# Two opening chunks ahead of the bias products, squares summed by token, and three smaller moves in a two-block layer kernel

### What does this kernel compute?

```python
# block 1: proj = rms_norm(x, norm_attn) @ w_in ; four kinds of attention with a bias rel_bias[t5_bucket(dist)]
#          h = x + group_normed(attentions) @ w_out ; h = h + mlp(rms_norm(h, norm_mlp))
# block 2:
def hybrid_layer(h, mem, ...):
    q, k, v, g, xb, yb = split(rms_norm(h, mix_norm_g) @ w_in)
    ret = silu(g) * head_group_norm(chunkwise_retention(rotary(q), rotary(k), v), ret_gn_g)
    h = h + concatenate([ret, rg_lru_group(xb, yb, ...)]) @ w_out        # the output product
    h = h + memory_cross_attention(rms_norm(h, ...), rms_norm(mem, ...), ...)   # ends in @ w_xo
    return h + peer_ffn(rms_norm(h, ...), ...)                            # 128 gathered experts for a token
```

### Which lines change?

- TensorE: two dense chunks first, then the bias products in two parts, one after the second chunk and one inside the third, as products of a 98-row operand (high and low part of the table stacked) in F32R. The row sums follow the second part.
- Squares: x is loaded a second time with tokens on partitions (2 MB); ScalarE squares it with a running sum, two instructions of 2048 columns, and scales the identity by the sums. GpSimd's 15 additions of this stage and ScalarE's 16 squares go.
- The four reloads of x ahead of `w_out` are issued by GpSimd in place of ScalarE.
- `three` takes each bank at that chunk's first product. At retention head 6 VectorE makes the next `wl` between the mean and the reciprocal; at head 7 ScalarE does a one-column Sqrt behind the Sigmoid.

```diff
 def three(hi, lo, where, gate, last):
-    b = [bank_of() for c in range(3)]
+    b = []
...
             j, k = first + 3 * part + c, 8 * part + k8
+            if k == 0:
+                b.append(bank_of())
...
-biases()
-for _ in chunks3(1, x1h, x1l, split_ready, "w_in"):
+for _ in chunks3(2, x1h, x1l, split_ready, "w_in"):
     pass
-for _ in chunks3(4, x1h, x1l, split_ready, "w_in", None, "attn"):
+biases(0)
+def bias_and_sums():
+    biases(1)
+    row_sums("attn")
+for _ in chunks3(1, x1h, x1l, split_ready, "w_in", None, bias_and_sums):
+    pass
+for _ in chunks3(2, x1h, x1l, split_ready, "w_in"):
     pass
...
 def biases(t):
+    if t == 0:
+        te.matmul(banks[3][0:16, :], rel_r[:, :], ohr_r, start=True, stop=True).then_inc(brow_mm, 1)
     for c in range(15):
         a, o = 256 + 128 * t - 16 * c - 31, (t * 15 + c) * 16
-        mm = te.matmul(banks[4][:, o:o + 16], oh[:, a:a + 128], rel[:, :], start=True, stop=True)
+        mm = te.matmul(banks[4][:, o:o + 16], oh_r[:, a:a + 128], rel_r[:, :], start=True, stop=True)
...
 # ScalarE
+def token_squares(t):
+    on.wait_ge(tokens_in, 16)
+    act(xtok[:, t, :], xtok[:, t, :], ACT.Square, accum_out=msq[:, t:t + 1]).then_inc(a_seq, seq.one())
+    on.wait_ge(a_seq, seq.n)
+    act(dmsq[:, t, :], ident, ACT.Copy, scale=msq[:, t:t + 1]).then_inc(tokens_in, 1)
...
-on.wait_ge(half_spent, SPENT["mem"])
-for q in range(4):
-    sc.dma_start(hT[:, 4 * q:4 * q + 4, :], A["xT"][:, 4 * q:4 * q + 4, :]).then_inc(h_back[q], 16)
...
 # GpSimd
-sum_squares("attn")
...
+on.wait_ge(half_spent, SPENT["mem"])
+for q in range(4):
+    gp.dma_start(hT[:, 4 * q:4 * q + 4, :], A["xT"][:, 4 * q:4 * q + 4, :]).then_inc(h_back[q], 16)
...
 # VectorE
-    on.wait_ge(sqd, k + 1)
     lower_of("w_in", k, hT, x1h, x1l, G("norm_attn", k))
...
-    r = root_of(f"ret{h}", banks[7], T, 128, 1e-5)
+    r = root_of(f"ret{h}", banks[7], T, 128, 1e-5, lower_ahead if h == 6 else None)
...
 # SyncE, behind the third weight load
+    sy.dma_start(xtok, A["x"]).then_inc(tokens_in, 16)
```

More of the change, by code:

```diff
@@ L139 @@
 WRITTEN = {name: (at, n) for name, (_, at, n) in NORMS.items()}
-SQUARES = {"attn": 0, "mlp": 16, "mix": 32, "xattn": 64, "ffn": 80}
-SUMMED = {"attn": 15, "mlp": 30, "mix": 60, "xattn": 75, "ffn": 90}
+SQUARES = {"attn": 0, "mlp": 0, "mix": 16, "xattn": 48, "ffn": 64}
+SUMMED = {"attn": 0, "mlp": 15, "mix": 45, "xattn": 60, "ffn": 75}
 FACTORS = {name: i for i, name in enumerate(SQUARES)}
@@ L244, in program @@
         parts.close()
+        sb("below_onehot", [P, 15872], scope=parts)
+        oh_r, ohr_r = (sb(name, [98, 512], F32R, parts)[:, :] for name in ("onehot_r", "rows_r"))
+        parts.close()
         area = sb("area", [P, 22528], scope=first)
@@ L258, in program @@
         mq, mk = ar(8, T), ar(8, T)
+        xtok = area[:, mla_at:mla_at + 4096].rearrange("p (a b) -> p a b", a=2)
         foxv = ar(2, 512)
@@ L266, in program @@
         cqm = [C("room", 1024).rearrange("p (a b) -> p a b", a=4), sb("cqm1", [P, 4, T], scope=first)[:, :, :]]
-        ohr, brow = flat(bias)[0:34, 4096:4608], flat(bias)[:, 4608:5120]
-        oh = flat(bias)[0:34, 5120:5632]
+        ohr, brow = flat(bias)[0:98, 4096:4608], flat(bias)[:, 4608:5120]
+        oh = flat(bias)[0:98, 5120:5632]
         memT = area[:, mla_at:mla_at + 4096].rearrange("p (a b) -> p a b", a=16)
         PcT = area[0:16, fox_at:fox_at + 2048].rearrange("p (a b) -> p a b", a=8)
-        rel = sb("rel", [34, 16], scope=first)
+        rel, rel_r = sb("rel", [98, 16], scope=first), sb("rel_r", [98, 16], F32R, scope=first)
         w2p = sb("w2p", [P, 160], scope=first)
@@ L280, in program @@
         kcmp, vcmp = sb("kcmp", [P, 15], scope=first), sb("vcmp", [16, 128], scope=first)
+        msq, dmsq = sb("msq", [P, 2], scope=first), sb("dmsq", [P, 2, P], scope=first)
         hk = sb("hk", [64, 2, 30], scope=first)
@@ L364, in program @@
         gains_in, ones_in, cst_in, rel_in = sem("gains_in"), sem("ones_in"), sem("cst_in"), sem("rel_in")
-        small_in, fcol, ohr_in, brow_out, onehot_in = (sem("small_in"), sem("fcol"), sem("ohr_in"), sem("brow_out"),
-                                                         sem("onehot_in"))
+        small_in, fcol, ohr_in, brow_out, tokens_in = (sem("small_in"), sem("fcol"), sem("ohr_in"), sem("brow_out"),
+                                                         sem("tokens_in"))
         mem_in, bias_in, decay_in, gates_in = sem("mem_in"), sem("bias_in"), sem("decay_in"), sem("gates_in")
@@ L509, in row_sums @@
                 on.wait_ge(ones_in, 16)
+                if stage == "attn":
+                    on.wait_ge(tokens_in, 18)
+                    factors.one()
+                    for t in range(2):
+                        mm = te.matmul(banks[5][:, t * P:(t + 1) * P], ones, dmsq[:, t, :], start=True, stop=True)
+                    mm.then_inc(sums_mm, 1)
+                    return
                 on.wait_ge(acc_in, SUMMED[stage])
@@ L569, in chunks3 @@
                             if c == 0 and mid:
-                                row_sums(mid)
+                                row_sums(mid) if isinstance(mid, str) else mid()
                             yield
@@ L639, in projections, with biases @@
                     yield from rows3(m1h, m1l, "mem")
[L642 to L650, removed]
-                        mm = te.matmul(banks[4][:, o:o + 16], oh[:, a:a + 128], rel[:, :], start=True, stop=True)
-                mm.then_inc(cb_mm, 1)
+            def biases(t):
+                on.wait_ge(rel_in, 18)
+                on.wait_ge(ohr_in, 34)
+                if t == 0:
+                    te.matmul(banks[3][0:16, :], rel_r[:, :], ohr_r, start=True, stop=True).then_inc(brow_mm, 1)
+                for c in range(15):
+                    a, o = 256 + 128 * t - 16 * c - 31, (t * 15 + c) * 16
+                    mm = te.matmul(banks[4][:, o:o + 16], oh_r[:, a:a + 128], rel_r[:, :], start=True, stop=True)
+                if t == 1:
+                    mm.then_inc(cb_mm, 1)
             rotation = Count()
@@ L1459, in recurrences @@
                     act(sg, g2[:, h, :], ACT.Sigmoid).then_inc(silu_in, 1)
+                    if h == 7:
+                        act(stat[0][:, 0:1], ones[:, 0:1], ACT.Sqrt)
                     yield
@@ L1584, in scalar @@
             sc.dma_start(rel[:, :], A["rel"]).then_inc(rel_in, 16)
-            sc.dma_start(ohr, A["ohr"]).then_inc(ohr_in, 16)
-            sc.dma_start(oh, A["cst"][0:34, CC["oh"]:CC["oh"] + 512]).then_inc(onehot_in, 16)
+            sc.dma_start(cst[:, 0:256], A["cst"][:, 0:256]).then_inc(ones_in, 16)
             on.wait_ge(gains_in, 16)
@@ L1591, in scalar @@
                 if k == 3:
+                    sc.dma_start(ohr, A["ohr"]).then_inc(ohr_in, 16)
+                    sc.dma_start(oh, A["cst"][0:98, CC["oh"]:CC["oh"] + 512]).then_inc(ohr_in, 16)
                     sc.dma_start(cst[:, 256:CC["room"]], A["cst"][:, 256:CC["room"]]).then_inc(cst_in, 16)
@@ L1594, in scalar, with one_hots @@
                     upper()
-            for _ in chunks3(range(1)):
-                pass
-            for _ in chunks3(range(1, 5), None, None, lambda: root_rd(rd, 1)):
+            def one_hots():
+                on.wait_ge(rel_in, 16)
+                act(rel_r[:, :], rel[:, :], ACT.Copy).then_inc(rel_in, 1)
+                on.wait_ge(ohr_in, 32)
+                act(ohr_r, ohr, ACT.Copy).then_inc(ohr_in, 1)
+                act(oh_r, oh, ACT.Copy).then_inc(ohr_in, 1)
+            def token_squares(t):
+                on.wait_ge(tokens_in, 16)
+                on.wait_ge(ones_in, 16)
+                act(xtok[:, t, :], xtok[:, t, :], ACT.Square, accum_out=msq[:, t:t + 1]).then_inc(a_seq, seq.one())
+                on.wait_ge(a_seq, seq.n)
+                act(dmsq[:, t, :], ident, ACT.Copy, scale=msq[:, t:t + 1]).then_inc(tokens_in, 1)
+            for step, _ in enumerate(chunks3(range(2))):
+                if step == 0:
+                    one_hots()
+                if step in (2, 4):
+                    token_squares(step // 2 - 1)
+            for _ in chunks3(range(2, 5), None, None, lambda: root_rd(rd, 1)):
                 pass
             weave(mixers(), projections(), 1.6)
-            on.wait_ge(half_spent, SPENT["mem"])
-            for q in range(4):
-                sc.dma_start(hT[:, 4 * q:4 * q + 4, :], A["xT"][:, 4 * q:4 * q + 4, :]).then_inc(h_back[q], 16)
             for _ in chunks3(range(16), behind("w_out", "mlp", uh, lambda n: G("norm_mlp", n), xh_in)):
@@ L1656, in own, with root_of @@
                 ins.then_inc(v_seq, seq.one())
-            def root_of(name, bank, width, count, eps):
+            def root_of(name, bank, width, count, eps, between=None):
                 i = ROOTS[name]
@@ L1662, in root_of @@
                 ve.tensor_scalar(r, bank[:, 0:width], 1.0 / count, eps, ALU.mult, ALU.add).then_inc(mean, 1)
+                if between:
+                    between()
```

(27 more changed lines are left out.)

### What did one profiled run look like?

One profiled execution on the slowest core, in us unless ns is written; L12 is line 12 of the kernel. 1 busy time (PEld: TensorE's weight loads), 2 busy tenths in 40 slices (PEclk: granted clock), 3 DMA queues, 4 the chain that ended last, 5 costly groups with the idle time before them and its releaser, 6 DMA issues.

```text
span 3304.7 us, 43323 instructions
## 1 busy us (share of the span) xinstructions
PE 3030.5 (92%) x17852; PEld 2369.6 (72%) x17852; DVE 1929.5 (58%) x2900; ACT 1282.4 (39%) x2364; POOL 360.7 (11%) x368
## 2 busy tenths in 40 slices
PE   8999999999999999999999999889888877777777
PEld 8889879999999999989989997444444333232332
DVE  6567665555555555676765454555555655555554
ACT  4555554444434345565544342222222222222222
POOL 1000000000000001100000012222212222222221
PEclk9999999999999999999999999999999989999999
DMA  7554446555555555544455448999999999999998
GB/s 216 191 198 150 157 141 221 186 180 182 188 179 182 188 179 195 194 166 153 153 180 203 141 154 362 431 430 430 431 430 431 430 425 431 431 431 431 431 431 361
DMA packets 94832, 910.78 MB, mean 276 GB/s; under 512 B 10464, under 2 KB 14952, under 8 KB 19756
## 3 DMA queue, kind: packets, MB, share of 16 engines
q0 software_dynamic: 38320, 541.61, 38.5%
q1 hardware_dynamic: 48672, 344.41, 30.0%
q10 hardware_dynamic: 7644, 21.99, 2.2%
HBM read 898.53 MB, written 9.45 MB: 275 GB/s over the span
## 4 chain that ended last, share of the span: by engine, by line
PE 66%; DMA 22%; DVE 7%; ACT 4%; issue 1%; ACTq 0%; POOL 0%; DVEq 0%; POOLq 0%
PE sums L561 15%; PE sums L563 15%; PE sums L562 15%; DMA area<-in_uv,cst 12%; PE sums L1042 9%; DMA ringx<-in_uv,cst 8%; DMA ring<-in_uv,cst 2%; PE sums L999 2%; DVE area L2337 2%; PE sums L623 1%; DVE wl L1725 1%; PE sums L625 1%; PE sums L624 1%; ACT cst L1088 1%; DVE ringx L2337 1%
## 5 line engine op out<-in xcount | busy, mean ns | idle before, releaser
L1725 DVE TENSOR_TENSOR wl<-ring,wh 128x1024 fp32r<-128x1024 f32 x612 | 749.9, 1230 | 583.8 <-ACT wh L1088 582.3
L1088 ACT ACTIVATE wh<-ring 128x1024 fp32r<-128x1024 f32 x612 | 643.5, 1054 | 456.3 <-PE sums L563 401.3
L1088 ACT ACTIVATE cst<-cst 128x1 f32<-128x1 f32 (+2 forms) x787 | 234.8, 299 | 913.6 <-DVE cst L2337 852.2
L1042 PE MATMUL sums<-area,cst 128*128 128x512 f32 x1032 | 477.2, 609 | 96.4 <-ACT cst L1088 96.3
L2337 DVE CUSTOM_DVE_ANT_0 area<-area 128x2048 f32<-128x2048 f32 x129 | 295.6, 2292 | 269.4 <-DMA area<-in_uv,cst 269.4
L1042 PEld LDWEIGHTS sums<-area,cst 128*128 128x128 f32 x1032 | 192.4, 193 | 360.7 <-issue 198.5
L561 PE MATMUL sums<-normed,wh 128*128 128x256 f32 x1440 | 407.2, 283 | 1.2 <-DVE wl L1725 1.2
L563 PE MATMUL sums<-normed,wl 128*128 128x256 f32 x1440 | 406.7, 282 | 0.0
L1042 PE MATMUL sums<-ringx,cst 128*128 128x512 f32 x680 | 323.8, 622 | 90.0 <-ACT cst L1088 90.0
L1042 PEld LDWEIGHTS sums<-ringx,cst 128*128 128x128 f32 x680 | 128.8, 196 | 272.7 <-ACT cst L1088 138.3
L2337 DVE CUSTOM_DVE_ANT_0 ringx<-ringx,area 128x2048 f32<-128x2048 f32 x86 | 197.1, 2291 | 184.5 <-DMA ringx<-in_uv,cst 184.5
(11 more groups left out here) (361 smaller groups left out, 5597.1 us busy)
## 6 DMA issues: line engine op xcount, KB each, us to landing
ring<-in_w_in_a SPq DMA_DIRECT2D x66, 1024.0 KB, 4.9
ring<-in_w_up SPq DMA_DIRECT2D x64, 1024.0 KB, 4.9
ring<-in_w_down SPq DMA_DIRECT2D x64, 1024.0 KB, 4.9
ring<-in_w_out SPq DMA_DIRECT2D x32, 1024.0 KB, 5.0
ring<-in_w_in_b SPq DMA_DIRECT2D x16, 1024.0 KB, 4.9
ring<-in_w_xk SPq DMA_DIRECT2D x16, 1024.0 KB, 5.3
ring<-in_w_xv SPq DMA_DIRECT2D x16, 1024.0 KB, 5.1
ring<-in_w_xq SPq DMA_DIRECT2D x16, 1024.0 KB, 5.0
```

What stands on the lines that cost most here:

```text
L1042: mm = te.matmul(sums[t][:, 512 * i:512 * i + 512], diag[:, n % 2, :], v[:, 512 * i:512 * i + 512], start=False, stop=n % 128 == 127)
L1088: return sc.activation(out, in_, f, **kw)
L1725: ve.tensor_tensor(wl[:, j % 3, :], ring[:, load % 3, j % 2 * 1024:j % 2 * 1024 + 1024], wh[:, j % 3, :], ALU.subtract).then_inc(lo_in, 1)
```

### What were the times without the change?

| | us |
|---|---|
| median of three runs | 3311.97 (3306.01 to 3312.02) |
| the profiled execution, its own time | 3307.08 |
| its span | 3304.7 |
| PE busy | 3030.5 (92%) |
| DVE busy | 1929.5 (58%) |
| ACT busy | 1282.4 (39%) |
| POOL busy | 360.7 (11%) |

### What happened to the run time?

The edit hardly moved the run time (-0.24%).

| | before | after |
|---|---|---|
| median, us | 3311.68 (10 runs, 3305.99 to 3312.35) | 3301.08 (10 runs, 3300.15 to 3301.69) |
| ratio, 95% interval | | 0.9976 [0.9968, 0.9984] |
| span of the profiled execution, us | 3304.7 | 3298.4 |

The ratio puts the change at about 8 us, and its interval at 5 to 11 us; the medians lie 10.6 us apart. The runs of before lie in a band of 6 us here (8 us, 3303.7 to 3311.9, in the 49 further runs taken beside the experiments), those of after in 1.5 us. The profiled execution of before is one of its faster ones, so the two traces differ by 6.3 us only.

What follows compares the result with a forecast made beforehand. TensorE's late dense start, with VectorE as late, was taken to bound the opening; opening 1.5, output product 1.5 to 2 and second product with reloads 0.7 made about 4 us off 3312: 3308 us, likeliest 3301 to 3313.

Steps and rivals of the forecast that it cites:

- Opening, size: Opening, dense chunks first: 1.5 us gained, a guess between -1 and 4.
- the term that was too small: Opening: second dense chunk ends near 32.4 us instead of 37.6, behind VectorE's x1l; 5 us gained.
- The bias products: Opening, now inside dense work: 30 at 0.08 to 0.12 us and one wide one cost about 3 us.
- the wait for a bank: Opening, before the fourth chunk: root and 1.75 us reciprocal must fit behind a 2.8 us half chunk; costs perhaps 0.5 us.
- the way to a slower kernel: Opening: TensorE at half rate through second chunk, extra 2 MB delaying one-hot loads and ScalarE's halves; 3316 us, slower 0.08.
- Output product: Retention head 6, where TensorE idles 3.4 us in 30: earlier low half and single banks return 1.5 to 2 us.
- Second such product and reloads: The second output product and GpSimd's reloads of x: perhaps 0.7 us gained together.
- Expert stage: Expert stage, after all the changes: should only shift in time.

Runs made afterwards that it cites:

- the product alone: Kernel before with banks taken singly, low half between mean and reciprocal at head 6, early root at head 7: 3304.82 us, ratio 0.9990.

### Why the forecast had the direction and half of the size

The forecast was about 4 us off 3312, so 3308 us, likeliest within 3301 to 3313, with a chance of 0.30 for more than 0.2% off. Measured were 3301.1 us and 0.24% (interval 0.16 to 0.32%): the direction is right, and the time lies at the very end of the range.

The main cause of the measured 8 us is the later parts of the change, not the opening that it is named for. With the two-block kernel's reloads, single banks and earlier low half alone, the time fell by 6.3 us (ratio 0.9981 [0.9972, 0.9990]); with the opening alone (dense chunks first, bias products between them, squares by token) by 2 us (0.9994 [0.9985, 1.0003]); on the same chip the slowest of 11 runs of the one (3303.8 us) is below the fastest of 11 of the other (3304.7). Within the later parts the output product is the larger: alone 3.3 us (0.9990 [0.9981, 0.9999]); the reloads alone 0.7 us (0.9998 [0.9989, 1.0007]). These two add up to 4.0 us and not to 6.3; with intervals of 3 us to either side the runs do not tell the two sums apart.

- **Opening, size.** The forecast was 1.5 us gained, between -1 and 4. The trace has 1.9 us at 258 us, and the opening alone measured 2 us, not told from zero. The sum came out, but by luck: of its terms one was too small by 5.4 us, and 4.2 us of losses were left out.
- **Opening, the term that was too small.** The forecast let VectorE's work on the low part of x end at 26.0 us as before and so the second chunk at 32.4. It ended at 27.05, because each piece of that work (128x256) takes 480 ns and no longer 947. The step that failed took VectorE's durations as its own. They had been lengthened by GpSimd's additions, which the change removes: with 15 such additions put back, feeding nothing, the median was 830 ns again. The Trainium skill, page "SBUF — State Buffer", section "SBUF: two separate sides", says that a VectorE instruction with two SBUF inputs and a GpSimd instruction that reads SBUF share a port pair which one of them holds for its whole length; these traces agree, with 947 and 830 ns beside the additions against 480 ns without.
- **Opening, the term that was left out.** The lead of 11.0 us at the second chunk's end (before, it ended at 38.0) shrank to 2.3 at the fourth chunk's start (41.5 against 43.7 us). The bias products took 3.6 us of it (forecast 3), the row sums 0.5, the wait for a bank 0.4 (forecast 0.5). The rest was not in the sum: 2.5 us of waiting for a weight half that ScalarE made only behind the 2 MB token copy, and about 1.7 us of half clock behind that wait. The forecast had named the 2 MB, together with a second chunk at half rate, as the way to a slower kernel. The 2 MB did hold up ScalarE's halves; the half rate came in the third chunk instead, for 3.4 us, and together they cost less than the gain. With the squares later in ScalarE's order this wait was gone and the kernel no faster (3302.4 us), since the next weight half landed late and TensorE waited 2.60 us for a bank.
- **Output product.** The forecast was 1.5 to 2 us from making a low half earlier and taking banks singly. In the traces the wait of 2.59 us became 0.55 us, worth 1.5 us right behind it in all five traces with this change and 1.0 to 1.5 us by the end of the retention heads. The mechanism held, at the lower end of its size.
- **Second such product and reloads.** The forecast was 0.7 us together. The traces show 0.9 us at the second product (the cross-attention's; between 1882 and 1925 us, in all five traces that have it) and 1.3 to 1.9 us at the reloads, where 3.10 us of DMA issue stood ahead of two rounded halves on ScalarE. By the traces this term was sized too small by a factor of three or more; the time of the reloads alone (0.7 us) is too uncertain to confirm it.
- **What one trace could not show.** The forecast priced TensorE's waits at their length. In two of three traces with the old output product the clock fell to 1.2 GHz for 3.4 us behind the 2.6 us wait, worth 1.4 to 1.5 us; in five with the new one it did not fall there. In two of these it fell at the next wait, of 2.3 to 2.4 us, but cost 0.5 us at most, since TensorE came later to a wait of 1.2 us that follows and had none there. The trace that the forecast rested on is the one without the fall, from an execution at 3307 us in a band up to 3312. The Trainium skill, page "TensorE: Matmul & The Clock Gate", section "HAM oscillation — how this bites in real kernels", tells of waits for a DMA behind which TensorE's next work starts at half rate. These traces agree for a wait for VectorE: the clock had fallen 0.4 us before the wait of 2.6 us ended in the one, and fell 1.1 us after its end in the other, with products of 0.41 us where they took 0.28. That this fall makes the whole band of 8 us is not shown: no trace of an execution at 3312 us was taken, and the product alone keeps a band of 6 us. The granted clock of the 49 further runs of before says that falls somewhere have a part in the band: its mean is 0.991 in the 16 fastest (3305.5 us on average) and 0.989 in the 16 slowest (3310.5 us). It does not say where, and every trace also has 12 to 16 falls in the expert stage.
- **Expert stage.** The forecast let it only shift. After took about 1 us longer in it than before, so that a lead of 7.4 us at 1953 us was 6.3 us in the span. The cause is open; with the later parts alone the stage gave back 0.3 us.

The two profiles mislead by themselves in one more place: 2.8 of their 6.3 us come from a fall of the clock at 465 us in before (6.8 us long), which no part of the change touches. It occurs in five of eight traces, for 3.4 or 6.8 us.

### What carries over to other kernels?

Before taking an engine's durations as fixed, see what ran beside it: a change that removes another engine's work can halve them. A short wait of TensorE in a dense stage costs more than its length when the clock falls behind it (here 1.4 to 1.5 us more behind 2.6 us), so look at several executions, not one. And when loads are added to an opening in which the DMA engines are already full, count their bytes as time, wherever their use stands.

### What did the runs show that was not expected?

- Beside additions of 128x256 on GpSimd, a VectorE instruction with two SBUF inputs of the same size took 947 ns (and 830 in another kernel) against 480 ns without.
- TensorE's clock can fall without a wait: 2.3 us into 4.1 us of back-to-back 64x15 products, with TensorE busy throughout (10.00 of the 10 us from 455 us on), it fell and stood at 1.2 GHz for 6.8 us, and a stage took 2.8 us longer than in an execution in which it did not fall.
- Slower VectorE work in the opening did not lengthen the kernel: with 15 additions on GpSimd that feed nothing it took 3298.8 us (6 runs) against 3301.1, though not run beside each other. The trace has a fall of the clock at another place; the cause is open.
